# Reordering the opening of a two-layer decoder kernel: spin products in early waits, another shared tile, and sums inside a pair

## The chip, the cores and the metric

The kernel runs on one core of a Trainium2 chip. The metric is the device time of one execution in microseconds; the median of three timed runs is compared, and one further execution was profiled.

## The reference

A two-layer decoder trunk works on 256 tokens of width 2048. A conditioning vector `c` is put through SiLU and multiplied with a wide matrix per layer (`ada_w`), which gives a shift, a scale and a gate for each sub-layer.

```python
c_act = jax.nn.silu(c)
for i in range(DEPTH):
    mod = c_act @ ada_w[i] + ada_b[i]
    sh_mix, sc_mix, g_mix, sh_mlp, sc_mlp, g_mlp = jnp.split(mod, N_MOD, axis=-1)
    h = modulate(rmsnorm(x, norm_mix[i]), sh_mix, sc_mix)     # h * (1 + scale) + shift
    mix = fox_mixer(h, ...) if i % 2 == 0 else short_conv_mixer(h, ...)
    x = x + g_mix[:, None, :] * mix
    h = modulate(rmsnorm(x, norm_mlp[i]), sh_mlp, sc_mlp)
    x = x + g_mlp[:, None, :] * sq_relu_mlp(h, mlp_w_up[i], mlp_w_down[i])
return rmsnorm(x, final_norm)
```

`fox_mixer` begins with one projection of `h` (2048 wide) to q, k, v and 16 forget logits; attention with a forget bias follows.

## The kernel before

All matrix products are made from two rounded halves of each operand (high and low part), three products for each. A weight block comes by DMA into a quarter of `raw`; ScalarE rounds it (`w_hi`), VectorE subtracts (`w_lo`), and TensorE uses both. Each such block of two 128-row slices is a *split*; the products of one split with `h` are a *pair*.

The change touches the opening, up to about 160 us. There the first modulation (shift and scale of layer 0) has to be made from 32 tiles of `ada_w` (1 MB each, two transfers) before `h` exists. To begin before all 32 are there, the opening goes by quarters of 512 columns, `m` = 0 to 3, eight tiles each:

- **Tiles.** Tile `t` = 8m + r holds two 128-row slices. VectorE multiplies each by its entry of SiLU(c) and adds it into an accumulator (`ada_step`, a step, L1461 and L1464). For *shared* tiles VectorE does the first slice alone, and TensorE does the second with 16 products of one column (`start_tile`, L596) into PSUM bank 6. Before the change r = 3 and r = 7 are shared in every quarter.
- **Sum.** `start_sum(m)` on TensorE (L605, 16 products of one column) adds the accumulator over its partitions into bank 6, once VectorE has made the quarter's last step. VectorE then stores the modulation (`start_store`, L1574), makes the gain, ScalarE modulates two slices of `x` (L1047) and rounds them (L1035), and VectorE subtracts the low part (`low`, L1600): then two slices of `h` are ready.
- **Pairs.** `start_pair(n)`, n = 0 to 39, ten in a quarter: two each of five weight units, in the order `ORDER = (1, 2, 0, 4, 3)`. Unit 2's pairs go by token (L516 to L518), the others by channel (L491 to L493). Units 2, 4 and 3 (`SHARED`) use the same PSUM banks 4 and 5 in turn. So before a unit's first pair of a quarter TensorE waits on `part_done` until the unit before it has been taken out of these banks: by ScalarE in quarter 0 (`first_part`, L1055), by VectorE in later ones (`add_part`, L1651). Pair 8, the first of unit 3, so waits for `first_part(1)`, which waits for pair 7.
- **ScalarE's order.** ScalarE runs its queue in the written order. In its loop for m = 1 it does `start_split(10)`, then `first_part(1)`, then split 11. `start_split(10)` waits until its weight block has landed, which is load 5 of the stream below.
- **VectorE's order** for m of 2 and more: the steps of the quarter's tile 0, `start_store(m-1)`, the next split, the steps of the quarter's tile 1, then `low`, the next split, `low`.
- **SyncE's stream.** One queue issues all tiles and weight blocks in a written order; after tiles 7, 8, 10, 12, 13 and so on, by `t % 8`, comes one weight load of 1 MB. Load 5 comes right behind tile 15. The six slots of `start_ring` make tile t wait until tile t-6 has been used (`start_steps`, `start_used`).
- **forget_logits(m)** (L655, L657) multiplies four slices of `h` for the forget gates.
- **spin(bank, n)** is n products of an identity matrix with itself, 512 columns each, whose result nobody reads (L630).

From pair 30 on, TensorE goes on with pairs 31 to 39, the rest of the projection, attention and the other layers; nothing of that is edited, but for GpSimd's first tiles (L474), which wait on the same two semaphores.

Of the kernel before, what the change touches and what calls it, by code (L numbers as in the profile page):

```python
# [22 lines left out]
KC = D // P  # L23
# [43 lines left out]

RING = 6
START_TILES = NG * KC // 2
START_STEPS = [14 * (t // 8) + (0, 2, 4, 6, 7, 9, 11, 13)[t % 8] for t in range(START_TILES + 1)]  # L70

# [40 lines left out]
def build(nc, x, c, ada_w, ada_b, norm_mix, norm_mlp, fox_w_in, fox_b_f, fox_w_out,  # L114
          conv_w_in, conv_w, conv_w_out, mlp_w_up, mlp_w_down, final_norm, out):
    ctx = ExitStack()
    with ctx:
# [214 lines left out]
        def at(u):  # L332
            return Unit(u, u % 2, u // 2, 4 if u in SHARED else None)
# [59 lines left out]
        @block.sync  # L393
        def _(sp):
            sp.dma_start(vrow[0:KC, 0, :], c.rearrange("b (k p) -> (b k) p", p=P)).then_inc(c_arrived, 16)

            def unit(u, w, row0, col):
                for q in range(NQ):
                    sp.wait_ge(split_ready, NE * (u - 1) + 2 * q + 2)
                    sp.dma_start(raw[:, q], quarter(w, row0, q, col)).then_inc(raw_arrived[q], 16)  # L400


            for t in range(START_TILES + N_START + 1):
                if t < START_TILES:
                    if t >= RING:
                        sp.wait_ge(start_steps, START_STEPS[t - RING + 1])
                        if t - RING >= 3:
                            sp.wait_ge(start_used, (t - RING + 1) // 4)
                    for b in range(2):
                        sp.dma_start(start_ring[:, t % RING, :, b, :], start_tile_of(t, b)).then_inc(start_arrived[t % RING], 16)  # L410
                i = {7: 0, 0: 1, 2: 2, 4: 3, 5: 4}.get(t % 8)
                if t >= 7 and i is not None:
                    m = (t - 7) // 8
                    load = N_START * m + i
                    if load >= NQ:
                        sp.wait_ge(split_ready, 2 * (load - NQ) + 2)
                    sp.dma_start(raw[:, load % NQ], quarter(fox_w_in[0], 0, m, D * (ORDER[i] % 3) + NU * (ORDER[i] // 3))).then_inc(raw_arrived[load % NQ], 16)

            def mlp(l, base):
                with sp.Fori(0, SLICES) as s:  # L420
                    for n in range(NG):
                        unit(base + 2 * NG * s + n, mlp_w_up[l], 0, D * s + NU * n)
                    for n in range(NG):
                        unit(base + 2 * NG * s + NG + n, mlp_w_down[l], KC * s, NU * n)

            for u in range(N_START, 3 * NG):
                unit(u, fox_w_in[0], 0, D * (u % 3) + NU * (u // 3))
            for n in range(NG):
                unit(U_OUT0 + n, fox_w_out[0], 0, NU * n)
            mlp(0, U_MLP0)  # L430
            for i in range(3 * NG):
                unit(U_CONV + i, conv_w_in[0], 0, D * (i % 3) + NU * (i // 3))
            for n in range(NG):
                unit(U_OUT1 + n, conv_w_out[0], 0, NU * n)
            mlp(1, U_MLP1)
            for a in range(TT):
                sp.wait_ge(y_ready[a], 1)
                sp.dma_start(out[0].rearrange("(a p) n -> p a n", p=P)[:, a, 0:OUT_CUT],
                             y[:, a, 0:OUT_CUT]).then_inc(out_written, 16)
            sp.wait_ge(out_written, 16 * 2 * TT)  # L440

        @block.gpsimd
        def _(pool):
# [23 lines left out]
            for t in range(KC * A_END):  # L467
                if t < TILES:
                    pool.wait_ge(start_steps, START_STEPS[START_TILES - 1 + t // 2])
                    if t >= 2:  # L470
                        pool.wait_ge(start_used, START_TILES // 4)
                else:
                    pool.wait_ge(ada_steps, t - TILES + 1)
                pool.dma_start(ada_raw[:, t % TILES, :], ada_tile(t // KC, t % KC)).then_inc(ada_arrived[t % TILES], 16)  # L474

        @block.tensor
        def _(pe):
            mm = nc.tensor.matmul
            turn = nc.tensor.transpose

            def chan_pair(un, e, rhs, slot=None, first=0, end=KC):
                slot = e % WR if slot is None else slot
                for kk in range(EK):
                    k = EK * e + kk
                    hi, lo = w_hi[:, slot, kk, :], w_lo[:, slot, kk, :]
                    xh, xl = rhs[:, k, 0, :], rhs[:, k, 1, :]
                    for j in range(NB):
                        o = ps[:, un.bank + j // 2, T * (j % 2):T * (j % 2 + 1)]
                        jc = slice(P * j, P * (j + 1))

                        mm(o, hi[:, jc], xh, start=(k == first and j % 2 == 0), stop=False, skip_group_check=True)  # L491
                        mm(o, hi[:, jc], xl, start=False, stop=False, skip_group_check=True)  # L492
                        last = mm(o, lo[:, jc], xh, start=False, stop=(k == end - 1), skip_group_check=True)  # L493
                return last

            def wide_pair(un, e, rhs):
# [89 lines left out]
            def start_tile(m, r):  # L586

                t = 8 * m + r
                if r == 3 and m:
                    pe.wait_ge(start_mod, m)  # L590
                pe.wait_ge(start_arrived[t % RING], 32 * (t // RING + 1))
                k = 2 * r + 1
                for b in range(2):
                    for j in range(NB):
                        col = NB * b + j
                        last = mm(ps[:, 6, col:col + 1], start_ring[:, t % RING, 1, b, P * j:P * (j + 1)],  # L596
                                  ca[:, k:k + 1], start=(r == 3 and b == 0 and j == 0), stop=False, skip_group_check=True)
                last.then_inc(start_used, 1)

            def start_sum(m):  # L600
# [29 lines left out]
                    mm(ps[:, bank, :], ident_r[:, :], ident_r[:, :].rearrange("p (o n) -> p o n", o=1).broadcast_to([P, NB, P]),  # L630
                       start=True, stop=True)

            def start_pair(n):
                u, e = start_order(n)
                first, end = 0, KC
                if n == 0:
                    pe.wait_ge(const_ready, 10)
                    spin(0, 7)
                    pe.wait_ge(x_copied, NG)
                if u in SHARED:  # L640
                    first, end = NB * (e // 2), NB * (e // 2 + 1)
# [1 line left out]
                        pe.wait_ge(part_done, len(SHARED) * (e // 2) + SHARED.index(u))  # L643
                pe.wait_ge(split_ready, n + 1)
                pe.wait_ge(h_ready, e + 1)
                (tok_pair if u == 2 else chan_pair)(at(u), e, h, n % WR, first, end).then_inc(split_used, 1)

            def forget_logits(m):

# [17 lines left out]
            def forget_sums():  # L667
# [7 lines left out]
                                  start=(a == 0), stop=(a == TT - 1))  # L675
                last.then_inc(f_done, 1)

            turn_vectors()
            start_tile(0, 3)
            turn_x(0)  # L680
            turn_x(1)
            turn_x(2)
            turn_x(3)
            pe.wait_ge(const_ready, 10)
            spin(0, 12)
            start_tile(0, 7)
            start_sum(0)
            for m in range(1, NG):
                n = PAIRS * (m - 1)
                if m > 1:  # L690
                    start_pair(n - 2)
                    start_pair(n - 1)
                start_pair(n)
                start_pair(n + 1)
# [4 lines left out]
                start_pair(n + 5)  # L699
                forget_logits(m - 1)  # L700
                start_pair(n + 6)
                start_tile(m, 7)
                start_pair(n + 7)
                start_sum(m)
            n = PAIRS * (NG - 1)
            start_pair(n - 2)
            start_pair(n - 1)
            forget_logits(NG - 1)
            for i in range(PAIRS):
# [197 lines left out]
        def _(act):  # L907
# [46 lines left out]
                row = KC * (b0 - 6)  # L954
                vec.append((vrow[row:row + KC * n, 2, :], bias1[KC * part:KC * (part + n), :]))
            act.dma_start(xr[:, :, :], x[0].rearrange("(a p) n -> p a n", p=P)).then_inc(x_arrived, 16)
            for dst, src in vec:
                act.dma_start(dst, src).then_inc(vec_arrived, 16)
            act.dma_start(bf[:, :], fox_b_f.rearrange("o h -> h o")).then_inc(vec_arrived, 16)
            act.dma_start(wf[:, :, :], fox_w_in[0].rearrange("(k p) n -> p k n", p=P)[:, :, 3 * D:3 * D + H]).then_inc(wf_arrived, 16)  # L960
# [1 line left out]
            def load_gate_bias():  # L962

                for (layer, part), g in GATE.items():
                    act.dma_start(gate_parts[:, NH * g:NH * (g + 1), :],
                                  ada_b[layer, D * part:D * (part + 1)].rearrange("(n j r) -> j n r", j=NA // BLK, r=BLK)
                                  ).then_inc(gate_bias_arrived, 16)

            act.wait_ge(c_step, 1)
            op(ce[:, 0, :], c_col[:, :], ACT.Exp, scale=-1.0).then_inc(c_exp, 1)  # L970

            def gate_write(i, g, n):

# [53 lines left out]
            scale_x(3)  # L1027
            copy_x(2)
            copy_x(3)
            act.wait_ge(wf_arrived, 16)  # L1030
            op(wf_hi[:, :, :], wf[:, :, :], ACT.Copy).then_inc(wf_split, 1)

            def high(i, e, rows=slice(0, T)):
                act.wait_ge(mod_even, NE * i + e + 1)
# [22 lines left out]
            for m in range(NG - 1):  # L1057
                n = PAIRS * m
                start_split(n)
                if m == 1:  # L1060
                    first_part(1)
                start_split(n + 1)
                start_pair(2 * m)
                start_pair(2 * m + 1)
                start_split(n + 2)
                if m == 1:
                    first_part(2)
                for i in range(3, PAIRS):
                    if m == 0 and i == 7:
                        first_part(0)  # L1070
                    start_split(n + i)
# [365 lines left out]
        def _(dve):  # L1437
# [120 lines left out]
            def start_tile(m, r):  # L1558
# [3 lines left out]
                if r == 0 and m >= 2:  # L1562
                    dve.wait_ge(start_summed, m - 1)
                dve.wait_ge(start_arrived[t % RING], 32 * (t // RING + 1))
                for kk in range(2 - (r % 4 == 3)):
                    k = 2 * r + kk
                    ada_step(k, start_accs[m % 2], start_ring[:, t % RING, kk, :, :], k, start_steps, START_STEPS[t] + kk)

# [98 lines left out]
            start_tile(0, 1)  # L1667
            copy_vectors()
            start_tile(0, 2)
            start_tile(0, 3)  # L1670
            start_stats()
            start_tile(0, 4)
            start_tile(0, 5)
            start_tile(0, 6)
# [1 line left out]
            for m in range(1, NG):  # L1676
                n, e = PAIRS * (m - 1), 2 * (m - 1)
                if m == 1:
                    start_store(0)
                    start_split(n)  # L1680
                    start_split(n + 1)
                    low(0, e)
                    low(0, e + 1)
                    start_tile(m, 0)
                    start_split(n + 2)
# [433 lines left out]
```

## Time and profile before

| what | value |
|---|---|
| median of 3 runs | 2296.85 us (2296.66 to 2297.17) |
| profiled execution: time, span | 2296.28 us, 2294.3 us |
| TensorE busy | 2252.3 us, 98% |
| VectorE, ScalarE, GpSimd busy | 74%, 48%, 8% |
| mean granted clock of TensorE | 0.997 |

The span runs from the first instruction to the last; the remaining 2 us of the execution lie around it. A busy share is of the whole span; the opening has to be read by its own stretches. A granted clock of 1.00 is 2.4 GHz, 0.50 is 1.2 GHz.

### The profile page before, as it was taken

To read this page: it belongs to the slowest core of one execution; us is meant where nothing else is said; L and a number is where in the kernel's file an instruction comes from. 1 tells how busy PE (TensorE), PEld (TensorE's weight loads), DVE (VectorE), ACT (ScalarE), POOL (GpSimd) and SP (SyncE) were. 2 spreads that over 40 slices of the span, in tenths; PEclk is the share of its full clock that TensorE was granted. 3 is DMA by queue.
4 is the path that set the end of the run, shared out by engine and by line. 5 is a ranking of instruction groups with operands and counts; after the bars stand their busy time and mean duration, and the time that the engine had idled before them with its cause. 6 is when DMAs were issued, how large, how long until landed. Compare 5 with 4: busy or idle time off the path is not lost.

```text
span 2294.3 us, 30019 instructions
## 1 busy us (share of the span) xinstructions
PE 2252.3 (98%) x11688; PEld 1918.9 (84%) x11688; DVE 1698.3 (74%) x1642; ACT 1095.7 (48%) x1264; POOL 172.6 (8%) x339
## 2 busy tenths in 40 slices
PE   6999999999999999999999999999999999999998
PEld 5999998878888888888887888887888888888886
DVE  6888999968958957967977888866895555555555
ACT  4455454464435435435545444446443543543553
POOL 0001121101101101101100111100110000000000
PEclk9999999999999999999999999999999999999999
DMA  9987999959968968978966888855986556565563
GB/s 363 386 320 258 347 354 364 349 188 319 339 214 301 348 213 286 338 236 272 335 238 238 310 326 331 317 184 168 320 302 218 185 184 202 184 195 190 184 213 117
DMA packets 271812, 615.71 MB, mean 268 GB/s; under 512 B 15472, under 2 KB 15808, under 8 KB 271296
## 3 DMA queue, kind: packets, MB, share of 16 engines
q1 hardware_dynamic: 220480, 437.56, 55.6%
q0 software_dynamic: 46080, 167.79, 20.1%
q10 hardware_dynamic: 5120, 8.49, 1.1%
q8 instruction: 96, 1.57, 0.3%
q14 instruction: 36, 0.29, 0.0%
HBM read 611.66 MB, written 2.13 MB: 268 GB/s over the span
## 4 chain that ended last, share of the span: by engine, by line
PE 92%; DVE 3%; DMA 2%; issue 1%; ACT 1%; SPq 0%; ACTq 0%; DVEq 0%
PE ps L516 19%; PE ps L518 19%; PE ps L517 19%; PE ps L504 16%; PE ps L505 8%; PE ps L491 2%; PE ps L492 2%; PE ps L493 2%; DMA start_ring<-in_ada_w_dram 2%; DVE acc L1464 1%; DVE square_out L1464 0%; PE ps L596 0%; DVE h L1600 0%; PE ps L623 0%; PE ps L880 0%
## 5 line engine op out<-in xcount | busy, mean ns | idle before, releaser
L916 ACT ACTIVATE w_hi<-raw 128x1024 fp32r<-128x1024 f32 x721 | 762.6, 1060 | 961.6 <-PE ps L518 691.9
L1444 DVE TENSOR_TENSOR w_lo<-raw,w_hi 128x1024 fp32r<-128x1024 f32 x721 | 877.6, 1222 | 449.8 <-ACT w_hi L916 448.5
L504 PE MATMUL ps<-h,w_hi 128*128 128x512 f32 x1536 | 541.4, 398 | 0.0
L516 PE MATMUL ps<-w_hi,mid 128*128 128x512 f32 x1280 | 500.0, 391 | 0.0
L518 PE MATMUL ps<-w_lo,mid 128*128 128x512 f32 x1280 | 498.4, 389 | 0.0
L517 PE MATMUL ps<-w_hi,mid 128*128 128x512 f32 x1280 | 498.4, 389 | 0.0
L505 PE MATMUL ps<-h,w_lo 128*128 128x256 f32 x1536 | 430.5, 280 | 0.0
L504 PEld LDWEIGHTS ps<-h,w_hi 128*128 128x128 f32 x1536 | 288.6, 188 | 71.6 <-DVE w_lo L1444 0.6
L516 PE MATMUL ps<-w_hi,h 128*128 128x512 f32 x756 | 298.6, 395 | 6.7 <-DVE h L1600 5.3
L518 PE MATMUL ps<-w_lo,h 128*128 128x512 f32 x756 | 294.7, 390 | 0.0
L517 PE MATMUL ps<-w_hi,h 128*128 128x512 f32 x756 | 294.6, 390 | 0.0
L505 PEld LDWEIGHTS ps<-h,w_lo 128*128 128x128 f32 x1536 | 290.1, 189 | 0.2
L474 POOL DMA_DIRECT2D ada_raw<-in_ada_w_dram x320 | 169.1, 528 | 1527.6 <-DVE acc L1461 553.7
L518 PEld LDWEIGHTS ps<-w_lo,mid 128*128 128x128 f32 x1280 | 240.3, 188 | 50.2
L516 PEld LDWEIGHTS ps<-w_hi,mid 128*128 128x128 f32 x1280 | 240.3, 188 | 50.0 <-DVE w_lo L1444 0.4
L517 PEld LDWEIGHTS ps<-w_hi,mid 128*128 128x128 f32 x1280 | 240.4, 188 | 49.1
L1464 DVE SCALAR_TENSOR_TENSOR hb<-ada_raw,ca,hb 128x1024 f32<-128x1024 f32 x150 | 191.5, 1277 | 3.3 <-DMA ada_raw<-in_ada_w_dram 2.5
L1464 DVE SCALAR_TENSOR_TENSOR acc<-ada_raw,ca,acc 128x1024 f32<-128x1024 f32 x150 | 191.7, 1278 | 2.1 <-DMA ada_raw<-in_ada_w_dram 0.9
L516 PEld LDWEIGHTS ps<-w_hi,h 128*128 128x128 f32 x756 | 142.0, 188 | 39.0 <-issue 9.6
L518 PEld LDWEIGHTS ps<-w_lo,h 128*128 128x128 f32 x756 | 141.9, 188 | 30.1
L517 PEld LDWEIGHTS ps<-w_hi,h 128*128 128x128 f32 x756 | 142.1, 188 | 27.8
L491 PE MATMUL ps<-h,w_hi 128*128 128x256 f32 x512 | 148.1, 289 | 1.3 <-DVE h L1600 1.3
(246 smaller groups left out, 1801.4 us busy)
## 6 DMA issues: line engine op xcount, KB each, us to landing
ada_raw<-in_ada_w_dram POOLq DMA_DIRECT2D x320, 512.0 KB, 6.4
raw<-in_mlp_w_up_dram SPq DMA_DIRECT2D x128, 1024.0 KB, 5.3
raw<-in_mlp_w_down_dram SPq DMA_DIRECT2D x128, 1024.0 KB, 5.8
raw<-in_fox_w_in_dram SPq DMA_DIRECT2D x48, 1024.0 KB, 10.9
raw<-in_conv_w_in_dram SPq DMA_DIRECT2D x48, 1024.0 KB, 7.9
start_ring<-in_ada_w_dram SPq DMA_DIRECT2D x64, 512.0 KB, 12.2
raw<-in_fox_w_out_dram SPq DMA_DIRECT2D x16, 1024.0 KB, 10.1
raw<-in_conv_w_out_dram SPq DMA_DIRECT2D x16, 1024.0 KB, 5.1
```

What stands on the lines that cost most here:

```text
L474: pool.dma_start(ada_raw[:, t % TILES, :], ada_tile(t // KC, t % KC)).then_inc(ada_arrived[t % TILES], 16)
L491: mm(o, hi[:, jc], xh, start=(k == first and j % 2 == 0), stop=False, skip_group_check=True)
L492: mm(o, hi[:, jc], xl, start=False, stop=False, skip_group_check=True)
L493: last = mm(o, lo[:, jc], xh, start=False, stop=(k == end - 1), skip_group_check=True)
L504: mm(o, hi[:, jc], both, start=(k == 0), stop=False, skip_group_check=True)
L505: last = mm(o[:, 0:T], lo[:, jc], rhs[:, k, 0, :], start=False, stop=(k == KC - 1), skip_group_check=True)
L516: mm(o, xh, hi, start=(k == first), stop=False)
L517: mm(o, xl, hi, start=False, stop=False)
L518: last = mm(o, xh, lo, start=False, stop=(k == end - 1))
L916: op(w_hi[:, e % WR], raw[:, e // 2, EK * (e % 2):EK * (e % 2 + 1)], ACT.Copy).then_inc(hi_ready, 1)
L1444: v.tensor_tensor(w_lo[:, e % WR], raw[:, e // 2, EK * (e % 2):EK * (e % 2 + 1)], w_hi[:, e % WR].bitcast(F32), ALU.subtract).then_inc(spl ...
L1464: v.scalar_tensor_tensor(slot, src, ca[:, col:col + 1], slot, ALU.mult, ALU.add).then_inc(steps, 1)
```

## The change

- **ScalarE, start.** SiLU's exponential is moved ahead of the issue of all but the first three of the vector loads.
- **Quarter 0.** Tiles 1, 3, 5 and 7 are shared in place of 3 and 7. TensorE's own order becomes: 20 spins, the vectors' transposes, 8 spins, tile 1, 14 spins, tile 3, 6 spins, the transposes of x by quarter with tile 5 and pairs of spins between them, tile 7, the sum. The 12 spins ahead of tile 7 go; `start_pair(0)` has 9 spins in place of 7. VectorE computes the norm's statistics ahead of tile 3.
- **First pairs.** ScalarE modulates the first two slices between splits 0 and 1, and rounds the forget weights after split 3. VectorE makes the first `low` between its splits 0 and 1.
- **Quarters 1 to 3.** Tile 6 of the quarter is shared in place of tile 7, and TensorE reaches it one pair later than it reached tile 7.
- **Sums.** `start_sum(1)` stands between the two halves of pair 9, so behind pairs 8 and 9 (first half), which stood behind it before. `start_sum(2)` and `start_sum(3)` stand one pair later (behind pairs 18 and 28).
- The counts that SyncE and GpSimd wait for follow the new sharing.

```diff
-START_STEPS = [14 * (t // 8) + (0, 2, 4, 6, 7, 9, 11, 13)[t % 8] for t in range(START_TILES + 1)]
+def start_shared(t):
+    return t % 8 in ((1, 3, 5, 7) if t < 8 else (3, 6))
+START_USED = [sum(start_shared(i) for i in range(t)) for t in range(START_TILES + 1)]
+START_STEPS = [2 * t - START_USED[t] for t in range(START_TILES + 1)]
...
-                        if t - RING >= 3:
-                            sp.wait_ge(start_used, (t - RING + 1) // 4)
+                        if START_USED[t - RING + 1]:
+                            sp.wait_ge(start_used, START_USED[t - RING + 1])
...
-                    if t >= 2:
-                        pool.wait_ge(start_used, START_TILES // 4)
+                    pool.wait_ge(start_used, START_USED[START_TILES - 1 + t // 2])
...
-            def chan_pair(un, e, rhs, slot=None, first=0, end=KC):
+            def chan_pair(un, e, rhs, slot=None, first=0, end=KC, between=None):
...
+                    if kk == 0 and between is not None:
+                        between()
...
                 if n == 0:
-                    pe.wait_ge(const_ready, 10)
-                    spin(0, 7)
+                    spin(0, 9)
...
+            pe.wait_ge(const_ready, 10)
+            spin(0, 20)
             turn_vectors()
+            spin(0, 8)
+            start_tile(0, 1)
+            spin(0, 14)
             start_tile(0, 3)
+            spin(0, 6)
             turn_x(0)
+            spin(0, 2)
             turn_x(1)
+            start_tile(0, 5)
+            spin(0, 2)
             turn_x(2)
+            spin(0, 2)
             turn_x(3)
-            pe.wait_ge(const_ready, 10)
-            spin(0, 12)
+            spin(0, 2)
             start_tile(0, 7)
             start_sum(0)
             for m in range(1, NG):
                 n = PAIRS * (m - 1)
-                if m > 1:
-                    start_pair(n - 2)
+                if m > 2:
                     start_pair(n - 1)
                 start_pair(n)
...
                 start_pair(n + 6)
-                start_tile(m, 7)
                 start_pair(n + 7)
-                start_sum(m)
+                if m == 1:
+                    start_pair(n + 8)
+                start_tile(m, 6)
+                if m == 1:
+                    start_pair(n + 9, lambda: start_sum(m))
+                else:
+                    start_pair(n + 8)
+                    start_sum(m)
             n = PAIRS * (NG - 1)
-            start_pair(n - 2)
             start_pair(n - 1)
...
-            for dst, src in vec:
+            for dst, src in vec[:3]:
                 act.dma_start(dst, src).then_inc(vec_arrived, 16)
+            act.wait_ge(c_step, 1)
+            op(ce[:, 0, :], c_col[:, :], ACT.Exp, scale=-1.0).then_inc(c_exp, 1)
+            for dst, src in vec[3:]:
+                act.dma_start(dst, src).then_inc(vec_arrived, 16)
...
-            act.wait_ge(wf_arrived, 16)
-            op(wf_hi[:, :, :], wf[:, :, :], ACT.Copy).then_inc(wf_split, 1)
...
-                start_split(n + 1)
+                if m:
+                    start_split(n + 1)
                 start_pair(2 * m)
+                if m == 0:
+                    start_split(n + 1)
                 start_pair(2 * m + 1)
                 start_split(n + 2)
+                if m == 0:
+                    start_split(n + 3)
+                    act.wait_ge(wf_arrived, 16)
+                    op(wf_hi[:, :, :], wf[:, :, :], ACT.Copy).then_inc(wf_split, 1)
                 if m == 1:
                     first_part(2)
-                for i in range(3, PAIRS):
+                for i in range(3 if m else 4, PAIRS):
...
-                for kk in range(2 - (r % 4 == 3)):
+                for kk in range(2 - start_shared(t)):
...
             start_tile(0, 2)
+            start_stats()
             start_tile(0, 3)
-            start_stats()
...
                     start_split(n)
+                    low(0, e)
                     start_split(n + 1)
-                    low(0, e)
```

## Rows read from the trace of the kernel before

**Rows 1.** The page's chain of work that ended last, by engine.

```profile
PE 92%; DVE 3%; DMA 2%; issue 1%; ACT 1%; SPq 0%; ACTq 0%; DVEq 0%
```

**Rows 2.** Stretches: PE, PEld, DVE, ACT, POOL busy, granted clock, DMA share, GB/s.

```profile
39.00:42.00 3.00, 3.00 (x19) 2.61 (x19) 1.56 (x4) 1.17 (x3) 0.00 (x0) 0.81 1.04 384
100.00:140.00 40.00, 39.13 (x299) 36.53 (x298) 36.08 (x35) 15.15 (x18) 0.00 (x0) 1.00 1.05 387
```

**Rows 3.** SyncE's queue by time: start, duration, what it issued.

```profile
58.53 1.29 SPq L417 DMA_DIRECT2D raw<-in_fox_w_in_dram  x1
59.92 4.29 SPq L410 DMA_DIRECT2D start_ring<-in_ada_w_dram  x2
```

**Rows 4.** TensorE by stretch: busy (instructions), granted clock, DMA share, GB/s.

```profile
43.80:47.70 3.90, 3.90 (x18) 0.50 1.05 387
47.70:51.30 3.60, 3.60 (x32) 1.00 1.06 388
71.60:75.00 3.40, 3.40 (x18) 0.50 1.05 387
```

**Rows 5.** TensorE by time in the opening: start, duration, instructions.

```profile
21.33 3.58 PE L596 MATMUL ps<-ca,start_ring 128*128 128x1 f32 x16 [7.25 <-DMA start_ring<-in_ada_w_dram]
...
36.74 1.84 PE L596 MATMUL ps<-ca,start_ring 128*128 128x1 f32 x16
38.44 1.93 PE L605 MATMUL ps<-ones,acc 128*128 128x1 f32 x16
...
43.79 0.55 PE L491 MATMUL ps<-h,w_hi 128*128 128x256 f32 x1 [0.74 <-DVE h L1600]
```

**Rows 6.** VectorE by time in the opening.

```profile
12.41 0.75 DVE L1461 TENSOR_SCALAR acc<-start_ring,ca 128x1024 f32<-128x1024 f32 x1 [2.46 <-DMA start_ring<-in_ada_w_dram]
...
24.43 9.41 DVE L1464 SCALAR_TENSOR_TENSOR acc<-start_ring,ca,acc 128x1024 f32<-128x1024 f32 x7 [0.20 <-DMA start_ring<-in_ada_w_dram]
```

**Rows 7.** ScalarE by time around the first sums of quarter 1.

```profile
71.59 1.06 ACT L932 ACTIVATE w_hi<-raw 128x1024 fp32r<-128x1024 f32 x1 [5.98 <-DMA raw<-in_fox_w_in_dram]
75.36 1.02 ACT L1055 ACTIVATE scratch<-ps 128x1024 f32<-128x1024 f32 x1 [2.71 <-PE ps L493]
```

**Rows 8.** TensorE by time from the end of quarter 1.

```profile
70.71 0.36 PE L491 MATMUL ps<-h,w_hi 128*128 128x256 f32 x1
...
76.86 0.36 PE L491 MATMUL ps<-h,w_hi 128*128 128x256 f32 x1
...
83.08 0.35 PE L491 MATMUL ps<-h,w_hi 128*128 128x256 f32 x1 [0.22 <-DVE h L1600]
...
88.90 0.40 PE L516 MATMUL ps<-w_hi,h 128*128 128x512 f32 x1
```

**Rows 9.** VectorE by time between the sums and quarter 2's first pair.

```profile
77.04 0.17 DVE L1574 TENSOR_TENSOR mod<-ps,vcol 128x8 f32<-128x8 f32 x1 [0.60 <-PE ps L605]
...
77.32 1.22 DVE L1455 TENSOR_TENSOR w_lo<-raw,w_hi 128x1024 fp32r<-128x1024 f32 x1
79.72 2.60 DVE L1464 SCALAR_TENSOR_TENSOR acc<-start_ring,ca,acc 128x1024 f32<-128x1024 f32 x2 [1.19 <-DMA start_ring<-in_ada_w_dram]
82.24 0.69 DVE L1600 TENSOR_TENSOR h<-hb,h 128x512 fp32r<-128x512 f32 x1
```

**Rows 10.** TensorE by time around quarter 3's first pairs.

```profile
110.86 1.84 PE L605 MATMUL ps<-ones,acc 128*128 128x1 f32 x16
112.57 0.36 PE L491 MATMUL ps<-h,w_hi 128*128 128x256 f32 x1
...
118.94 0.36 PE L491 MATMUL ps<-h,w_hi 128*128 128x256 f32 x1 [0.38 <-DVE h L1600]
```

**Rows 11.** VectorE by time between the sums and quarter 3's first pair.

```profile
114.19 0.15 DVE L1574 TENSOR_TENSOR mod<-ps,vcol 128x8 f32<-128x8 f32 x1
...
118.11 0.68 DVE L1600 TENSOR_TENSOR h<-hb,h 128x512 fp32r<-128x512 f32 x1
```

**Rows 12.** GpSimd's queue by time after the opening.

```profile
193.77 0.53 POOL L474 DMA_DIRECT2D ada_raw<-in_ada_w_dram  x1 [47.52 <-DVE acc L1461]
```

More of the change, by code:

```diff
@@ L596, in start_tile @@
                         last = mm(ps[:, 6, col:col + 1], start_ring[:, t % RING, 1, b, P * j:P * (j + 1)],
-                                  ca[:, k:k + 1], start=(r == 3 and b == 0 and j == 0), stop=False, skip_group_check=True)
+                                  ca[:, k:k + 1], start=(r == (3 if m else 1) and b == 0 and j == 0), stop=False, skip_group_check=True)
                 last.then_inc(start_used, 1)
@@ L631, in spin, with start_pair @@
                        start=True, stop=True)
-            def start_pair(n):
+            def start_pair(n, between=None):
                 u, e = start_order(n)
@@ L645, in start_pair @@
                 pe.wait_ge(h_ready, e + 1)
-                (tok_pair if u == 2 else chan_pair)(at(u), e, h, n % WR, first, end).then_inc(split_used, 1)
+                (tok_pair if u == 2 else chan_pair)(at(u), e, h, n % WR, first, end, between=between).then_inc(split_used, 1)
             def forget_logits(m):
@@ L967, in load_gate_bias @@
                                   ).then_inc(gate_bias_arrived, 16)
-            act.wait_ge(c_step, 1)
-            op(ce[:, 0, :], c_col[:, :], ACT.Exp, scale=-1.0).then_inc(c_exp, 1)
             def gate_write(i, g, n):
```

## The prediction

> **What bounds the kernel now.** I read the chain of waits first: TensorE holds 92% of it [rows 1], so a microsecond counts if it moves the time at which TensorE reaches its last product. From pair 30 on nothing of TensorE's work is edited; the question is how much earlier or later it gets there. Next the stretches: through the opening the DMA engines are over 100% busy at 384 to 388 GB/s, whatever TensorE does [rows 2, 4]. SyncE's queue shows why: a weight load's issue takes 1.29 us and the next begins 0.1 us behind it [rows 3], so the queue is pushed back by the engines and seldom waits for a free slot. So a transfer lands when the bytes ahead of it have passed, and the order of the bytes isn't edited. Two landings matter: load 5 lets ScalarE begin split 10 at 71.59 after 5.98 us of idling, and tile 17 lets VectorE go on at 79.72 after 1.19 us [rows 7, 9]. TensorE and the stream are nearly in balance here, so last I looked for the places where the stream ends a wait.
>
> **The opening up to pair 0.** VectorE's last step of quarter 0 ends at 24.43 + 9.41 = 33.84; TensorE starts tile 7 at 36.74, the sum at 38.44 and pair 0 at 43.79 [rows 5, 6]. With the 12 spins gone and TensorE warmed (16 one-column products took 3.58 us before, 1.84 once faster [rows 5]), the sum could start at 33.84 at best: it gains 0 to 4.6 us, and pair 0 with it; I take 4 us. The half-speed stretch at 43.8 (18 products in 3.90 us against 32 in 3.60) costs before 3.90 / 2 = 1.95 us, the one at 71.6 another 1.70 [rows 4]; both may go. The earlier exponential is worth nothing: VectorE's first step waited 2.46 us for tile 0 itself [rows 6]. Fewer VectorE steps gain nothing either while tile 7 lands last. The vector loads go out later, behind the exponential; turned late, they delay tiles 1 and 3 on TensorE, which eats into the 4 us. The moved splits, `low` and rounding of the forget weights only matter ahead of pairs 0 to 3. All of this has a buffer behind it, as follows.
>
> **Quarter 1, the step that I think decides.** Pair 8 now stands ahead of the sum. It needs the shared banks, so `first_part(1)`, which ScalarE does behind split 10, which needs load 5. Before, that copy ran at 75.36 behind pair 7 and was covered by the sum [rows 7, 8]. Now it can run at 71.59 + 1.06 = 72.65 at the earliest and ends 1.02 us later, at 73.67. Would TensorE be there sooner? Pair 7 started at 70.71 behind tile 7's 1.70 us, which are moved: even with no gain in the opening it would end at 70.71 - 1.70 + 2.91 = 71.92, with one at 66 to 70 (a pair is (88.90 - 83.08) / 2 = 2.91) [rows 5, 8]. So TensorE stands idle 2 to 7 us, and whatever the opening gained ends in this wait. From 73.67: pair 8 2.91, tile 6 1.70, half of pair 9 1.46, sum 1.71 [rows 5, 8, 10]: the sum ends at 81.45, where before it ended at 76.86.
>
> Then as before [rows 9]: the store 0.18 behind the sum at 81.63 (77.04 - 76.86); the next split 0.28 later at 81.91; the two steps of tile 17 behind it at 83.13, for the tile now has landed; `low` 2.52 later at 85.65; pair 10 another 0.84 later (83.08 - 82.24), at 86.49. Before, pair 10 started at 83.08 with pairs 0 to 9 done, as here. **+3.4 us.** Behind the sum TensorE has half a pair, so it idles 86.49 - 81.45 - 1.46 = 3.6 us, where before pairs 8 and 9 covered all but 0.22.
>
> **The clock in the two gaps.** The granted clock stood at 0.81 over 39 to 42, so fell at 40.9, behind 32 one-column products, some spins and little else; it fell again at 71.6 behind 16 of them [rows 2, 4, 5]. It was back at 47.7 after 3.9 us of pairs, and at 75.0 after 3.4. The gap ahead of pair 8 holds no work at all, and the gap ahead of pair 10 follows 16 one-column products and half a pair, so I expect half speed behind both. The price is bounded by nothing (no fall) and by half of the longest low stretch, (47.7 - 40.9) / 2 = 3.4 us. For pair 8 I take the 1.95 us of the row in which idling led into pairs; for pair 10, 2.55, midway between 1.70 and 3.4, since one-column products and idling come together there. **+1.95 and +2.55 us.**
>
> The Trainium skill's page "TensorE: Matmul & The Clock Gate" (section "Why this matters for your kernels") says to leave no idle gap between bursts of matmuls, or the engine goes back to half rate. It speaks against this change, which opens two. Rows 4 show falls behind one-column products, and none behind pure idling: by these alone pair 8's term would go and the sum be 7.4 us, by the page it stays at 9.4.
>
> **Quarters 2 and 3.** From pair 10 to the sum TensorE took 110.86 - 83.08 = 27.78 us before; one pair more makes 30.69, the sum's end 32.40, the store 32.58. From store to pair 20 it is 118.94 - 114.19 = 4.75 [rows 10, 11] (split, tile 25's steps, `low`): pair 20 comes 37.33 us behind pair 10, against 118.94 - 83.08 = 35.86 [rows 8, 10]. **+1.5 us**, because one pair (2.91) instead of two covers the chain. TensorE idles 2.0 us there instead of 0.38 [rows 10]; a fall would cost up to 1.70 more, I take none, as none showed behind 0.38. In quarter 3 a pair and the forget products still cover the chain, which has no tile in it: nothing. The new place of `add_part`, ahead of pairs 18 and 28, is hidden by tile 6's 1.70 us. GpSimd's first tiles wait for later products, but their first use was 47.5 us away [rows 12]: nothing. SyncE now waits for tile 14 on TensorE (to about 78.3, or 82 at half speed) ahead of tile 20; the transfers already queued cover a few microseconds of that.
>
> **Sum.** 3.4 + 1.95 + 2.55 + 1.5 = +9.4 us, on the profiled execution's 2296.28: 2305.7. The median lies 0.57 above that execution, so 2306.2.
>
> **The rivals.**
> - *The clock holds in one gap or both.* Then +4.9 to +7.5 us: 2301.7 to 2304.3. For it: it held through 0.22 and 0.38 us of waiting [rows 8, 10]. Against: these gaps are ten times as long.
> - *The half-speed stretch lasts from pair 8 through the sum*, since one-column products don't bring the clock back. Pair 8 to sum are 7.78 us at full speed, so +7.8 in place of 1.95: +15.2, 2312.1. For it: both falls followed such products [rows 4, 5]. It decides if the clock isn't back when pair 8 ends.
> - *The stream moves with the opening*, since slots are released sooner, and so lands load 5 and tile 17 up to 4.6 us earlier. Then pair 8's gap shrinks to under a microsecond, pair 10 comes at 81.9, and -1.2 + 2.55 + 1.5 = +2.8 us, 2299.7: not slower by what can be told. Against: the constant rate and the issues end to end [rows 2 to 4]. It decides if load 5 is split before about 69.
> - *TensorE's own work is all that counts* and no new wait shows: 4.6 from the earlier sum, 1.95 and 1.70 from the clock, -8.2 us, 2288.7. It needs `first_part(1)` before pair 7 ends, so load 5 some 5 us earlier, and a chain to pair 10 that half a pair covers; the rows give 4.8 us for it [rows 8, 9].
>
> The Trainium skill's page "DMA: Bandwidth & Descriptors" (section "Where 436 GB/s comes from") puts the memory's limit for one core at about 358 GB/s; the trace shows 387, so the measured rate stands. By the page load 5 could come no sooner either.
>
> **Chances and range.** The forecast 0.55 (its own range 2303 to 2309), the clock holding 0.15, half speed through the sum 0.13, the stream moving 0.12, TensorE's work alone 0.05. A measurement of this kernel can tell about 0.2%, 4.6 us. Faster by that: 0.05. Within: the moving stream, and a part of the holding clock whose 4.9 us lies next to the bound, 0.18. Slower: the rest, 0.77. The range runs from the moving stream's 2299.5 to the long half-speed stretch, 2312.5.
>
> **What would show it.** Right: ScalarE's copy L1055 near 72.6, with TensorE idle ahead of it for some microseconds; the first sum of quarter 1 ending after 81; pair 10 near 86.5 or later; granted clock 0.50 behind both gaps; pair 20 some 37 us or more behind pair 10. Wrong: split 10 starting well before 71.5, pair 10 before 84, or a clock of 1.00 throughout.

## The result and the profile after

The change makes the kernel slower: 2306.95 us, median of 5 runs (2305.15 to 2309.71), against 2297.17 for five runs of the kernel before on the same chip; ratio 1.0043, 95% interval 1.0032 to 1.0053. The forecast was 2306.2. The profiled execution took 2305.15 us, 8.87 more than the one profiled before.

First the chain of waits by engine. It hardly differs from [rows 1], but that DMA's 2% are gone: TensorE still holds nearly all of it, and what it lost shows only by time.

```profile
PE 92%; DVE 2%; issue 1%; ACT 1%; ACTq 0%; DVEq 0%
```

TensorE by time (start, duration, instructions, idle before and what ended it), to be laid beside [rows 5, 8, 10]; L605 is a shared tile, L614 a sum, L498 opens a channel pair, L663 the forget products:

```profile
35.33 1.93 PE L614 MATMUL ps<-ones,acc 128*128 128x1 f32 x16
...
40.65 0.41 PE L498 MATMUL ps<-h,w_hi 128*128 128x256 f32 x1
...
73.45 0.58 PE L498 MATMUL ps<-h,w_hi 128*128 128x256 f32 x1 [3.97 <-ACT scratch L1075]
...
78.69 1.84 PE L605 MATMUL ps<-ca,start_ring 128*128 128x1 f32 x16
80.39 0.36 PE L498 MATMUL ps<-h,w_hi 128*128 128x256 f32 x1
...
81.91 1.84 PE L614 MATMUL ps<-ones,square_out 128*128 128x1 f32 x16
83.61 0.36 PE L498 MATMUL ps<-h,w_hi 128*128 128x256 f32 x1
...
88.55 0.36 PE L498 MATMUL ps<-h,w_hi 128*128 128x256 f32 x1 [3.27 <-DVE h L1627]
...
127.34 0.36 PE L498 MATMUL ps<-h,w_hi 128*128 128x256 f32 x1 [1.83 <-DVE h L1627]
...
160.46 0.36 PE L498 MATMUL ps<-h,w_hi 128*128 128x256 f32 x1
...
165.31 0.40 PE L663 MATMUL ps<-h,wf_hi 128*16 128x512 f32 x1 [1.74 <-DVE h L1627]
...
166.69 0.28 PE L498 MATMUL ps<-h,w_hi 128*128 128x256 f32 x1
```

The opening did gain: sum(0) and pair 0 come 3.1 us earlier (40.65 against 43.79). All of it is gone at pair 8 (73.45), which TensorE reaches 3.97 us before it can begin. Pair 10 (88.55) is 5.47 us later than before, pair 20 (127.34) 8.40, pair 30 (166.69) 10.28. In the kernel before, the forget products ahead of pair 30 had waited for nothing:

```profile
154.99 0.40 PE L655 MATMUL ps<-h,wf_hi 128*16 128x512 f32 x1
...
156.41 0.28 PE L491 MATMUL ps<-h,w_hi 128*128 128x256 f32 x1
```

ScalarE by time shows why pair 8 waits, beside [rows 7]:

```profile
71.43 1.06 ACT L953 ACTIVATE w_hi<-raw 128x1024 fp32r<-128x1024 f32 x1 [6.18 <-DMA raw<-in_fox_w_in_dram]
72.40 1.00 ACT L1075 ACTIVATE scratch<-ps 128x1024 f32<-128x1024 f32 x1
```

Split 10 got load 5 at 71.43 (71.59 before): the stream hasn't moved. The copy of the banks (L1075) stands behind it, and pair 8 behind the copy. VectorE by time, beside [rows 9], is the chain behind the late sum: store, split, tile 17's two steps, `low`; the last two rows are the two `low` of quarter 3.

```profile
83.79 0.17 DVE L1601 TENSOR_TENSOR mod<-ps,vcol 128x8 f32<-128x8 f32 x1 [7.50 <-PE ps L614]
...
84.07 1.22 DVE L1482 TENSOR_TENSOR w_lo<-raw,w_hi 128x1024 fp32r<-128x1024 f32 x1
85.20 2.60 DVE L1491 SCALAR_TENSOR_TENSOR acc<-start_ring,ca,acc 128x1024 f32<-128x1024 f32 x2
87.72 0.69 DVE L1627 TENSOR_TENSOR h<-hb,h 128x512 fp32r<-128x512 f32 x1
...
162.82 0.69 DVE L1627 TENSOR_TENSOR h<-hb,h 128x512 fp32r<-128x512 f32 x1 [0.69 <-ACT h L1055]
...
164.57 0.68 DVE L1627 TENSOR_TENSOR h<-hb,h 128x512 fp32r<-128x512 f32 x1
```

TensorE by stretch (length, busy with count, granted clock, DMA share, GB/s), beside [rows 4]: half speed over pair 8, full by tile 6, half again behind the gap ahead of pair 10; the stream runs at 386 to 387 GB/s all the while.

```profile
73.45:78.60 5.15, 5.14 (x24) 0.50 1.05 386
78.60:82.00 3.40, 3.40 (x32) 1.00 1.05 387
88.55:92.20 3.65, 3.65 (x18) 0.54 1.05 387
92.30:95.80 3.50, 3.50 (x31) 1.00 1.05 386
```

### The profile page after: what moved, and what is told of

The parts are those of the page before. It is cut to its first block, busy times and chain, and to the rows that moved or that the text cites. A ratio compares the mean times of both kernels' runs of the same rounds, so it can differ in the third digit from the quotient of the medians.

```text
span 2303.3 us, 30177 instructions
## 1 busy us (share of the span) xinstructions
PE 2266.3 (98%) x11766; PEld 1930.5 (84%) x11766; DVE 1696.3 (74%) x1640; ACT 1095.3 (48%) x1264; POOL 172.5 (7%) x339
## 4 chain that ended last, share of the span: by engine, by line
PE 92%; DVE 2%; issue 1%; ACT 1%; ACTq 0%; DVEq 0%
PE ps L525 19%; PE ps L527 19%; PE ps L526 19%; PE ps L513 16%; PE ps L514 8%; PE ps L498 2%; PE ps L499 2%; PE ps L500 2%; DVE acc L1491 0%; DVE h L1627 0%; PE ps L605 0%; PE ps L901 0%; PE ps L861 0%; PE ps L571 0%; ACT h L1055 0%
## 5 line engine op out<-in xcount | busy, mean ns | idle before, releaser
L525 PE MATMUL ps<-w_hi,mid 128*128 128x512 f32 x1280 | 499.7, 390 | 0.0
L525 PE MATMUL ps<-w_hi,h 128*128 128x512 f32 x756 | 298.3, 395 | 6.6 <-DVE h L1627 5.3
L525 PEld LDWEIGHTS ps<-w_hi,mid 128*128 128x128 f32 x1280 | 240.3, 188 | 49.8
L525 PEld LDWEIGHTS ps<-w_hi,h 128*128 128x128 f32 x756 | 141.9, 188 | 39.2 <-issue 9.6
L498 PE MATMUL ps<-h,w_hi 128*128 128x256 f32 x512 | 149.2, 291 | 9.5 <-DVE h L1627 5.1
```

Of the source, the lines that this page charges most:

```text
L525: mm(o, xh, hi, start=(k == first), stop=False)
```

## The experiments

**The theory.** Three things make the loss: pair 8 waits for load 5 through the copy; less of TensorE's work covers the chain behind each sum; and the clock is at half speed behind the gaps. **The rivals.** The new opening does harm itself; the clock alone is the loss; or the sums' places alone. Each run had five rounds, beside the kernel before on the same chip. Ratios below are against that; pairs are placed in the profiled execution of each.

**The new opening alone** (quarters 1 to 3 as before).

```diff
-    return t % 8 in ((1, 3, 5, 7) if t < 8 else (3, 6))
+    return t % 8 in ((1, 3, 5, 7) if t < 8 else (3, 7))
...
-                if m > 2:
+                if m > 1:
+                    start_pair(n - 2)
                     start_pair(n - 1)
...
+                start_tile(m, 7)
                 start_pair(n + 7)
-                if m == 1:
-                    start_pair(n + 8)
-                start_tile(m, 6)
...
-                    start_pair(n + 8)
-                    start_sum(m)
+                start_sum(m)
...
+            start_pair(n - 2)
             start_pair(n - 1)
```

> Only the new quarter 0 (spins, tiles 1, 3, 5 and 7 shared, the moved exponential, statistics, splits and first low); quarters 1 to 3 and the sums are as before. Theory of the waits: pair 0 starts near 40.6 as in the changed kernel, but pair 10 again near 83.0, since tile 17 lands near 79.6 whatever the opening does; the time is that of the kernel before within 2 us (ratio 0.999 to 1.001). Rival, the new opening itself costs (65 spins, two more shared tiles): slower by 3 us or more. Rival, an earlier opening is carried to the end: faster by 3 us or more.

2297.17 against 2296.94: 1.0001 (0.9992 to 1.0010). Pair 0 came at 40.6 and the lead was gone by tile 7 of quarter 1; pair 10 came at 84.21, not at 83.0. TensorE by time, then by stretch:

```profile
68.78 3.57 PE L605 MATMUL ps<-ca,start_ring 128*128 128x1 f32 x16 [1.94 <-DMA start_ring<-in_ada_w_dram]
...
120.01 0.36 PE L498 MATMUL ps<-h,w_hi 128*128 128x256 f32 x1 [0.38 <-DVE h L1623]
```
```profile
68.90:75.60 6.70, 6.70 (x32) 0.50 1.05 387
```

TensorE waited there for tile 15's transfer, and the clock then took more than was left: pair 20 came 1.07 us later than before. The opening neither does the harm nor brings a gain.

**Sum(1) put back ahead of pairs 8 and 9**, all else as changed.

```diff
-                if m > 2:
+                if m == 2:
+                    start_pair(n - 2)
+                if m > 1:
                     start_pair(n - 1)
...
-                if m == 1:
-                    start_pair(n + 9, lambda: start_sum(m))
-                else:
+                if m > 1:
                     start_pair(n + 8)
-                    start_sum(m)
+                start_sum(m)
```

> The changed kernel with only sum(1) put back ahead of pairs 8 and 9; tile 6, the new quarter 0 and the later sums 2 and 3 stay. Theory of the waits: pair 10 near 83.0 and no fall of the clock ahead of it; what is left against the kernel before is one pair less cover behind sum(2) (pair 20 some 37.3 us behind pair 10, 1.5 us more than before) and behind sum(3) (1.7 us of idling ahead of the forget products of quarter 3): 3.2 us slower than before, 5 to 6 us faster than the changed kernel. Rival, the later sums 2 and 3 cost most: less than 3 us faster than the changed kernel.

2301.07, 1.0022 (1.0013 to 1.0031). TensorE, then VectorE:

```profile
83.37 0.35 PE L498 MATMUL ps<-h,w_hi 128*128 128x256 f32 x1 [1.59 <-DVE h L1625]
...
120.68 0.36 PE L498 MATMUL ps<-h,w_hi 128*128 128x256 f32 x1 [1.83 <-DVE h L1625]
...
158.60 0.40 PE L663 MATMUL ps<-h,wf_hi 128*16 128x512 f32 x1 [1.74 <-DVE h L1625]
```
```profile
80.02 2.61 DVE L1489 SCALAR_TENSOR_TENSOR acc<-start_ring,ca,acc 128x1024 f32<-128x1024 f32 x2 [1.86 <-DMA start_ring<-in_ada_w_dram]
```

Pair 10 is back where it was (83.37 against 83.08; now tile 17's landing decides, as before, although the clock, against the expectation, was at half speed from 74.8 to 78.4), and 5.9 of the 9.8 us are gone by the medians. What is left is the later place of sum(2) and sum(3): pair 20 stands 37.31 behind pair 10, as the forecast's 37.33, and the forget products wait another 1.74. So sum(1)'s place is the greater part and not the whole.

**ScalarE's copy ahead of split 10.**

```diff
-                start_split(n)
                 if m == 1:
                     first_part(1)
+                start_split(n)
```

> The changed kernel, with ScalarE's copy first_part(1) ahead of split 10. Theory of the waits: the copy runs behind pair 7 (ends near 69.5), pair 8 starts near 70.7 instead of 73.45 and the clock holds there; sum(1) ends near 78.4, pair 10 starts near 83.4 instead of 88.55, still behind a gap of 3.5 us with the clock at 0.50 behind it; 5 us faster than the changed kernel, still some 4 to 5 us slower than before. Rival, the order of ScalarE doesn't matter and pair 8 waits for something else (its own split, the stream): pair 8 stays near 73.4 and the time doesn't move.

2303.62, 1.0028 (1.0017 to 1.0039), 3.3 us less than the changed kernel by the medians. ScalarE, then TensorE:

```profile
70.96 1.02 ACT L1075 ACTIVATE scratch<-ps 128x1024 f32<-128x1024 f32 x1 [5.60 <-PE ps L500]
71.88 2.00 ACT L953 ACTIVATE w_hi<-raw 128x1024 fp32r<-128x1024 f32 x2
```
```profile
72.04 0.38 PE L498 MATMUL ps<-h,w_hi 128*128 128x256 f32 x1 [1.11 <-ACT scratch L1075]
...
84.87 0.36 PE L498 MATMUL ps<-h,w_hi 128*128 128x256 f32 x1 [3.27 <-DVE h L1627]
```

The copy now starts as soon as pair 7 ends; the gap is 1.11 us, what the copy itself takes. The clock stayed at full over pair 8. Pair 10 came at 84.87 and not at the 83.4 expected, since in this execution the clock had been at half speed from 54.4 to 61.2. The gap ahead of pair 10 is untouched, 3.27 us.

**Both gaps filled with products that add zero**, 16 ahead of pair 8's start and 15 ahead of pair 10's.

```diff
+FILL = {8: 16, 10: 15}
...
+            def fill(bank, count):
+                for _ in range(count):
+                    mm(ps[:, bank, :], nf[:, 0:P], ident_r[:, :].rearrange("p (o n) -> p o n", o=1).broadcast_to([P, NB, P]),
+                       start=False, stop=False, skip_group_check=True)
...
+                if n in FILL:
+                    fill(2, FILL[n])
```

> The changed kernel, with products of a zero block added into bank 2 in TensorE's two gaps (16 ahead of pair 8, 15 ahead of pair 10), which change nothing in the sums. Both waits stay as they are; only the engine's activity in them changes. If the clock falls for want of activity in the gaps: granted clock 1.00 behind both, pair 8 at 73.5, the sum's end near 81.5 instead of 83.7, pair 10 near 86.5, pair 20 near 123.8 instead of 127.3, and 4 us faster than the changed kernel. Rival, the clock costs nothing of its own since the chain behind it waits for transfers anyway: pair 10 and the time stay. Rival, the one-column products alone bring the clock down: it falls in the same places in spite of the filling.

2304.29, 1.0029 (1.0018 to 1.0039). TensorE by stretch, then by time:

```profile
73.70:76.70 3.00, 3.00 (x26) 1.00 1.06 388
...
86.60:92.30 5.70, 5.70 (x49) 1.00 1.05 387
...
124.40:127.70 3.30, 3.30 (x17) 0.50 1.05 387
```
```profile
86.56 0.28 PE L499 MATMUL ps<-h,w_hi 128*128 128x256 f32 x1
...
123.80 0.35 PE L499 MATMUL ps<-h,w_hi 128*128 128x256 f32 x1 [1.82 <-DVE h L1636]
```

The waits are those of the changed kernel (pair 8 starts 0.21 us later, at 73.66, behind the last of the filling) and the clock stays at 1.00 from the first gap to pair 20: pair 10 comes at 86.56, pair 20 at 123.80. The forecast without its clock terms has 86.49 and 123.82. So the clock costs 2.0 us at pair 10 (2.2 with those 0.21) and 3.5 at pair 20 (127.34 less 123.80), and the rest are the waits. Then it fell behind the unfilled 1.82 us ahead of pair 20 and took part of this back: 2.7 us are left in the medians.

**The forget products of quarter 3 behind pair 30.**

```diff
-            forget_logits(NG - 1)
             for i in range(PAIRS):
...
+                if i == 0:
+                    forget_logits(NG - 1)
```

> The changed kernel with the forget products of quarter 3 behind pair 30 instead of ahead of it. In the changed kernel TensorE idles 1.74 us ahead of them, as they need all four slices of h of quarter 3. If that is the missing term: no idling behind pair 29, pair 31 1.7 us earlier than in the changed kernel against pair 20, and the time 1.7 us lower (too little to be told from the times alone). Rival, pair 30 waits for the same h: it idles as long.

2305.67, 1.0039 (1.0025 to 1.0053). The idle time behind pair 29 was 0.09 us in place of 1.74, and pairs 22 to 32 took 36.99 us in place of 38.62 (counted from pair 22, since in this execution the clock had fallen behind pair 20's start): the wait and its place are shown. Pair 30 then begins without waiting:

```profile
165.00 0.36 PE L498 MATMUL ps<-h,w_hi 128*128 128x256 f32 x1
```

The total can't tell 1.6 us apart here.

**Sums back and `low` ahead of tile 1's steps.** All three sums stand right behind tile 6, ahead of two pairs again; the new quarter 0 and the shared tile 6 stay. TensorE's order is edited as in the runs above, VectorE's so:

```diff
                     start_split(n)
-                    start_tile(m, 1)
                     low(0, e)
                     start_split(n + 1)
                     low(0, e + 1)
+                    start_tile(m, 1)
```

> The new quarter 0 and the shared tile 6, all three sums put back ahead of the two pairs that cover them, and on VectorE in quarters 2 and 3 both `low` ahead of the steps of the quarter's tile 1. If the steps of tile 17 are what holds pair 10 back whenever the sums come early enough: pair 10 starts right behind pair 9, near 81.8 instead of 83.4 (run with sum(1) put back), without idling, pair 20 without idling too, and pair 30 near 154.5 (before 156.41, new quarter 0 alone 157.5): 2 us faster than before, at the edge of what can be told. Rival, the stream itself holds quarter 2 back (load 5, tile 16): pair 10 still at 83 or later and the time that of before.

2298.09 against 2296.82, 1.0004 (0.9995 to 1.0013): a miss. Behind pair 4's start no wait over 0.1 us was left on TensorE, but the clock fell all the same. TensorE by time, then by stretch:

```profile
69.62 1.84 PE L605 MATMUL ps<-ca,start_ring 128*128 128x1 f32 x16
71.51 3.04 PE L614 MATMUL ps<-ones,square_out 128*128 128x1 f32 x16
```
```profile
75.20:78.60 3.40, 3.40 (x17) 0.50 1.06 389
...
113.20:116.40 3.20, 3.20 (x17) 0.50 1.05 387
147.30:153.90 6.60, 6.60 (x32) 0.50 0.96 354
```

Tile and sum are 32 one-column products in a row, with no idle time between them; the clock falls inside the sum in two quarters and 1.3 us behind it in the other.

**The same with the one-column products apart**: tile 6 ahead of pair 7, and four zero products around tile 3 of quarter 1, where the clock had fallen at 55.0 us in the run before.

```diff
+FILL = {4: 2}
...
+                if m == 1:
+                    fill(2, 2)
...
-                start_pair(n + 7)
                 start_tile(m, 6)
+                start_pair(n + 7)
                 start_sum(m)
```

> As the run with the sums back and `low` first, but tile 6 stands ahead of pair 7, so that its one-column products and the sum's are apart, and two products of a zero block are added into bank 2 ahead of and behind tile 3 of quarter 1. If the falls of the clock in quarter 1 come from one-column products and idling together: no fall between 45 and 85, pair 10 near 79 and pair 30 near 152, 4 us faster than before. Rival, the order of these products doesn't matter: falls in the same places, and the time of the run without them.

2294.71, 0.9994 (0.9985 to 1.0003). The clock stayed at 1.00 from 42.4 on. But pair 30 came at 156.12, not at 152, for VectorE's longer block of steps now held up two splits. TensorE, then VectorE:

```profile
87.56 0.47 PE L526 MATMUL ps<-w_hi,h 128*128 128x512 f32 x1 [2.06 <-issue]
...
125.15 0.47 PE L526 MATMUL ps<-w_hi,h 128*128 128x512 f32 x1 [2.08 <-issue]
```
```profile
81.01 5.31 DVE L1498 SCALAR_TENSOR_TENSOR acc<-start_ring,ca,acc 128x1024 f32<-128x1024 f32 x4
86.24 2.35 DVE L1489 TENSOR_TENSOR w_lo<-raw,w_hi 128x1024 fp32r<-128x1024 f32 x2
```

**The changed kernel with copy first and `low` first**, the two edits above together.

> The changed kernel with two orders alone repaired: ScalarE's copy ahead of split 10, and on VectorE both `low` ahead of the steps of the quarter's tile 1; the sums stay where the change put them. Theory of the waits: the chain behind the sums shrinks by tile 1's 2.5 us, so pair 8 near 70.6 to 72, sum(1) ends near 78.4 to 80, pair 10 some 2 us behind it plus half a pair, near 81.5 to 83; pair 20 without more than 0.5 us of idling; the 1.7 us ahead of the forget products of quarter 3 stay. Within 2 us of before, 8 us faster than the changed kernel. Rival, the sums' late places cost by themselves: still 4 us or more slower than before.

2302.91, 1.0030 (1.0018 to 1.0042): a miss too, for the same reason. Pair 10 came at 80.86, ahead of the kernel before, and pair 20 at 118.76; but the waits moved two pairs on (L525 opens a token pair), the last took the clock with it, and the 1.74 us ahead of the forget products stayed.

```profile
88.91 0.47 PE L525 MATMUL ps<-w_hi,h 128*128 128x512 f32 x1 [2.07 <-issue]
...
127.94 0.47 PE L525 MATMUL ps<-w_hi,h 128*128 128x512 f32 x1 [3.20 <-issue]
```

**The clock-held kernel with those splits first too.**

```diff
                     low(0, e + 1)
+                    if m > 2:
+                        add_part(m - 2, 2)
+                    start_split(n + 2)
                     start_tile(m, 1)
+                    start_split(n + 3)
                 start_tile(m, 2)
-                if m > 2:
-                    add_part(m - 2, 2)
-                if m > 1:
-                    start_split(n + 2)
-                    start_split(n + 3)
```

> As the run with the clock held (new quarter 0, sums back, tile 6 ahead of pair 7, four zero products), but on VectorE in quarters 2 and 3 the split of pairs 12 and 22 also stands ahead of tile 1's steps, and the one behind it ahead of tile 2's. That run idled 2.06 us ahead of pair 12 and 2.08 ahead of pair 22, since these splits stood behind the moved steps. Theory of the waits: both gaps under 0.5 us, pair 30 at 152 to 153, and 4 us faster than before (ratio 0.998). Rival, the waits only move on to a later pair: pair 30 at 156 as in that run.

2293.15 against 2296.76, 0.9982 (0.9973 to 0.9991): ahead of both kernels. From pair 0 to pair 30 TensorE never idles over 0.1 us, and pair 30 comes at 151.38, 5.0 us earlier than before. Which of its edits the gain needs, the shared tile 6 and the zero products among them, no run separates. TensorE by stretch:

```profile
35.20:42.00 6.80, 6.80 (x26) 0.50 1.05 386
...
45.00:85.00 40.00, 39.86 (x305) 1.00 1.05 386
85.00:160.00 75.00, 74.98 (x567) 1.00 1.04 383
```

**That kernel with the old quarter 0** (tiles 3 and 7 shared, the old order and spins on TensorE, the old order on ScalarE and VectorE).

> As the run with splits first too, but with the quarter 0 of the kernel before (its spins, shared tiles, statistics, exponential and first splits). It asks what the new quarter 0 is worth once no transfer wait stands behind it. If the opening's gain was only swallowed by the waits: pair 0 near 43.8 instead of 41 to 42.5, pair 30 2 to 4 us later than in that run, and the time near that of before. Rival, quarter 1 waits for tiles 11 and 15 anyway and swallows it still: pair 30 and the time as in that run.

2294.08, 0.9986 (0.9977 to 0.9995). Pair 0 at 43.41 against 42.53, pair 30 at 151.69 against 151.38. With no wait behind it, the new quarter 0 still brings nothing that can be told. In the run above, TensorE waited 1.66 us for tile 7's transfer, and the clock was at half speed from 35.2, inside tile 7's products, to 42.0 (first row above); with the old quarter 0 the same stretch had 0.87.

## Why the prediction was right, and where its terms were off

The sign, the mechanism and the size held. By its own steps, with the times after:

| term of the sum | forecast | measured |
|---|---|---|
| waits to pair 10 | +3.4 | +3.14 (5.47 less 2.33); 3.27 with the gaps filled (86.56 less 83.08, less the filling's 0.21) |
| clock over pair 8 | +1.95 | +2.33 (tile 6 comes 5.24 behind pair 8's start, a pair is 2.91) |
| clock behind pair 10 | +2.55 | +1.48 (pair 20 comes 38.79 behind pair 10, 37.31 in the run with sum(1) put back, whose clock was full there) |
| less cover behind sum(2) | +1.5 | +1.45 (37.31 less the 35.86 of before) |
| quarter 3 | 0 | +1.88 (pair 30 +10.28 less 8.40) |
| from pair 30 to the end | 0 | -1.41 (8.87 less 10.28) |

- **The opening.** 4 us were taken, 3.1 came, and as said they end in pair 8's wait. That the new opening costs nothing further, and that its gain is lost even without that wait, the run with the new opening alone and the run with the old quarter 0 show.
- **Pair 8.** The copy ran at 72.40 for 72.65 forecast, behind split 10, behind load 5 that landed when it had before. The run with the copy first cuts the wait to the copy's own length.
- **The chain behind sum(1).** Store to pair 10 as forecast: the sum ends 4.94 us before pair 10, forecast 5.04. Tile 17 had landed, as said.
- **The clock.** It fell in the first gap and 0.3 us behind the second, and was back before tile 6 and before the sum, so the long half-speed rival is out. The price behind pair 10 was mis-sized: I went midway up to the longest stretch because one-column products and idling meet there, and it was a plain fall, 18 products in 3.65 us.
- **Quarter 3, the step that failed.** The forecast let "a pair and the forget products" cover the chain. But the forget products need four slices of `h`, so also the second `low`, which ends at 165.25; only pair 29 stood ahead of them, and it ended 1.74 us before they could begin. They are no cover; they are what waits. Moved behind pair 30 they don't wait.
- **Behind pair 30** 1.4 us came back. Between 842 and 932 us, where nothing is edited, the profiled execution gained 1.65 us on the one of before. The copy-first, the clock-held and the copy-and-low-first runs gained as much there in theirs; the other seven gained nothing, among them the run with the forget products moved, which has the changed kernel's late sums. So it goes with the execution and not with the change, and its cause stays open; executions of one kernel differ by more (2305.15 to 2309.71).
- **Luck.** The close sum owes something to errors that cancel: 1.88 us left out in quarter 3 and 0.38 too little for the clock over pair 8, against 1.07 too much for the clock behind pair 10 and this 1.4. The median, too, lay 1.80 above the profiled execution, not 0.57.

Of the rivals, the holding clock and the moving stream needed what didn't happen: the clock fell twice, and load 5 came at 71.43. TensorE's work alone needed that no wait shows; there were 3.97, 3.27, 1.83 and 1.74 us. The clock is a part only, since with both gaps filled pair 10 is still 3.5 us late.

## What to carry to other kernels

Before a sum, or any product that starts a chain on other engines, is moved behind work, add up the chain and what TensorE has left to do behind the new place: each pair taken from the cover comes back as a wait unless something else is the bound. Count as cover only work whose own inputs don't come from that chain, and follow every in-order engine back one instruction: here a copy was ready and stood behind a split that waited for a transfer. When one wait is removed, look at what the steps put off were holding up; it took three such moves in a row, with short products kept apart and four zero products for the clock, before a gain showed.

## What the runs showed of the hardware

I had not expected the clock to fall while TensorE shows no idle time. In the run with the sums back, 32 one-column products in a row brought it to 0.50 in each of quarters 1 to 3 (from 72.1, 113.1 and 147.2). With a pair between each 16, and four zero products, it stayed at 1.00 from 42.4 to 160; the run changed both at once, so which of them held the clock is not shown. Neither order decides by itself. The kernel before has a pair between the same 16 and 16 in quarter 1, and its clock fell at 71.6, inside that pair, without a wait [rows 4]. And in the run with filled gaps tile 7 and the sum of quarter 0, 32 in a row, went by at full speed:

```profile
33.70:40.50 6.80, 5.93 (x41) 1.00 1.05 387
```

Idle gaps are as mixed. The clock fell behind 3.97, 3.27, 3.20 and, in two runs, 1.82 us, and not behind 1.83 us in the changed kernel or 2.06 and 2.08 us in the clock-held run. Each of these is one profiled execution, so they are cases and give no rule.

Products that add zero held it through the gaps. The Trainium skill's page "TensorE: Matmul & The Clock Gate" (section "Why this matters for your kernels") tells to leave no long idle gap between bursts. The run with filled gaps agrees, with 86.56 for pair 10 in place of 88.55, but the falls behind one-column products come without a gap, which that rule doesn't cover.
